# Score matmuls with the keys' low parts on 64 rows of the array, even and odd heads on different rows and banks

## The edit

The four matmuls with the keys' high part stay as they are, on 128 rows. The four with the low part now use the 64 rows that hold the high part of the head's queries (rows 0 to 63 for an even head, 64 to 127 for an odd one), so that the product of both low parts is no longer computed. They come first, all four, then the four on 128 rows; before, the two alternated. The scores of heads 0 and 2 now lie in one PSUM bank and those of 1 and 3 in the other (before: 0 and 1, 2 and 3). The number of matmuls and of weight loads is the same.

```diff
+        def s_of(head):
+
+            return s_ps[:, 2 * (head % 2) + head // 2, :]
...
+                keys = slice(b * P, (b + 2) * P)
+
                 for head in range(UNIT_HEADS):
-                    for part in (1, 0):
-                        ins = nc.tensor.matmul(s_ps[:, head, :], qu[:, UNIT_HEADS * g + head, token_cols(b)],
-                                               kk[:, g // 2, part, b * P:(b + 2) * P], start=part == 1, stop=part == 0)
+                    high = slice(HD * (head % 2), HD * (head % 2) + HD)
+                    nc.tensor.matmul(s_of(head), qu[high, UNIT_HEADS * g + head, token_cols(b)],
+                                     kk[high, g // 2, 1, keys], start=head < 2, stop=False, skip_group_check=True)
+                for head in range(UNIT_HEADS):
+                    ins = nc.tensor.matmul(s_of(head), qu[:, UNIT_HEADS * g + head, token_cols(b)],
+                                           kk[:, g // 2, 0, keys], start=False, stop=True, skip_group_check=True)
                 ins.then_inc(scores_ready, 1)
...
                     ins = nc.vector.tensor_tensor_reduce(
-                        out=prob[:, k, head, :], in0=s_ps[:, head, :], in1=mask[:, b, :],
+                        out=prob[:, k, head, :], in0=s_of(head), in1=mask[:, b, :],
```

## What the kernel has to compute

```python
N_HEADS, N_KV_HEADS, HEAD_DIM, BLOCK = 16, 2, 64, 128
q = rope(q.reshape(b, t, N_HEADS, HEAD_DIM), positions)
k = rope(k.reshape(b, t, N_KV_HEADS, HEAD_DIM), positions)
# queries of a block of 128 against the keys of the block before and of their own
logits = jnp.einsum('bqkgd,bskd->bkgqs', qblk, kblk).astype(jnp.float32) * scale
logits = jnp.where(valid, logits, -jnp.inf)
m = jnp.maximum(jnp.max(logits, axis=-1, keepdims=True), sink)
p = jnp.exp(logits - m)
```

## The kernel as it stood

| | |
|---|---|
| time, median of 3 runs | 308.91 us (307.8 to 308.95) |
| the profiled execution's own time | 308.5 us |
| its span on the slowest core | 306.7 us |
| cores' spans | 303.8 to 306.7 us |
| TensorE matmul busy | 291.7 us (95%), 1653 instructions |
| TensorE weight loads busy | 255.5 us (83%), 1653 instructions |
| VectorE busy | 229.5 us (75%) |
| ScalarE busy | 171.8 us (56%) |
| TensorE on the chain that ended last | 83% |

### Profiler output for the unedited kernel

How to read it: one execution, slowest core, us unless ns; L and a number is a source line. 1 busy time by engine, 2 the same in 40 slices (tenths; PEclk the granted TensorE clock), 3 DMA queues, 4 the chain that set the end, 5 groups by cost and what they waited for, 6 DMA issues and landing times.

```text
span 306.7 us, 4358 instructions; the slowest of 8 cores (303.8 to 306.7 us)
## 1 busy us (share of the span) xinstructions
PE 291.7 (95%) x1653; PEld 255.5 (83%) x1653; DVE 229.5 (75%) x391; ACT 171.8 (56%) x291; POOL 4.4 (1%) x18
## 2 busy tenths in 40 slices
PE   5589999989999999999999999999999999999992
PEld 4479887979999998999998888888888888888881
DVE  1377969899989898898989999996544557556615
ACT  3445454546696577768686867695455334533420
POOL 1000000000000000000000000000000000000001
PEclk9969999999999999999999999999999999999998
DMA  6973665651744454444344463448946556464003
GB/s 148 281 273 141 201 213 166 205 180 33 240 141 157 170 167 173 155 142 137 137 139 138 143 240 131 173 142 266 268 153 223 182 190 222 137 191 153 0 0 138
DMA packets 8660, 51.29 MB, mean 167 GB/s; under 512 B 1344, under 2 KB 1600, under 8 KB 3008
## 3 DMA queue, kind: packets, MB, share of 16 engines
q1 hardware_dynamic: 8640, 51.02, 51.1%
HBM read 49.96 MB, written 1.05 MB: 166 GB/s over the span
## 4 chain that ended last, share of the span: by engine, by line
PE 83%; DVE 8%; DMA 3%; ACT 2%; issue 2%; SPq 1%; DVEq 0%; POOLq 0%; POOL 0%; ACTq 0%
PE ring_ps L338 31%; PE ring_ps L329 20%; PE ring_ps L315 13%; PE side_ps L338 7%; DMA x_rows<-x 3%; DVE w_lo L746 3%; PE side_ps L446 2%; PE side_ps L432 2%; PE side_ps L421 2%; DVE att L743 1%; PE ring_ps L389 1%; PE ring_ps L383 1%; DVE qu L746 1%; PE side_ps L370 1%; DVE h_both L746 1%
## 5 line engine op out<-in xcount | busy, mean ns | idle before, releaser
L746 DVE TENSOR_TENSOR w_lo<-w_raw,w_hi 128x1024 fp32r<-128x1024 f32 x90 | 109.3, 1220 | 27.9 <-ACT w_hi L546 27.4
L546 ACT ACTIVATE w_hi<-w_raw 128x1024 fp32r<-128x1024 f32 x90 | 93.8, 1055 | 64.4 <-PE ring_ps L338 39.8
L329 PE MATMUL ring_ps<-h_both,w_hi 128*128 128x512 f32 x192 | 69.3, 398 | 0.0
L338 PE MATMUL ring_ps<-w_hi,h_both 128*128 128x512 f32 x192 | 60.0, 390 | 0.0
L329 PE MATMUL ring_ps<-h_both,w_lo 128*128 128x256 f32 x192 | 49.8, 280 | 0.0
L315 PE MATMUL ring_ps<-h_both,w_hi 128*128 128x258 f32 x256 | 46.1, 282 | 0.0
L338 PEld LDWEIGHTS ring_ps<-w_hi,h_both 128*128 128x128 f32 x192 | 36.0, 188 | 7.5
L329 PEld LDWEIGHTS ring_ps<-h_both,w_hi 128*128 128x128 f32 x192 | 35.8, 188 | 6.5
L315 PEld LDWEIGHTS ring_ps<-h_both,w_hi 128*128 128x128 f32 x256 | 39.4, 188 | 0.3
L338 PE MATMUL ring_ps<-w_lo,h_both 128*128 128x512 f32 x96 | 37.4, 389 | 0.0
L329 PEld LDWEIGHTS ring_ps<-h_both,w_lo 128*128 128x128 f32 x192 | 36.3, 189 | 1.3
(11 more groups left out here) (110 smaller groups left out, 383.2 us busy)
## 6 DMA issues: line engine op xcount, KB each, us to landing
w_raw<-weights SPq DMA_DIRECT2D x44, 1024.0 KB, 6.0
w_raw<-weights SPq DMA_DIRECT2D x2, 512.0 KB, 9.7
x_rows<-x SPq DMA_DIRECT2D x2, 512.0 KB, 10.8
out<-zc SPq DMA_DIRECT2D x4, 256.0 KB, 2.3
zc<-x SPq DMA_DIRECT2D x1, 512.0 KB, 3.3
prob<-g_post SPq DMA_DIRECT2D x1, 512.0 KB, 8.0
mask<-masks SPq DMA_DIRECT2D x1, 384.0 KB, 11.8
rope<-tables SPq DMA_DIRECT2D x1, 192.0 KB, 12.1
```

Source lines behind the costliest of these rows:

```text
L329: ins = nc.tensor.matmul(dst, w, moving, start=kt == 0 and n == 0, stop=kt == KT - 1 and n == 1)
L338: ins = nc.tensor.matmul(dst, left[:, kt, cols], w[:, a, :], start=kt == 0 and n == 0, stop=kt == KT - 1 and n == 2)
L546: return nc.scalar.activation(dst, src, ACT.Copy)
L746: return nc.vector.tensor_tensor(dst, a, b, ALU.subtract)
```

## Expected

TensorE was taken to set the pace from 73 us on. From 308.91 us, 1.7 us saved by overlap less 0.8 us for row-count switches gave 0.9 us off: likeliest 308.1 us, within 306.9 to 309.6.

## On the chip

The kernel needs nearly the same time, 0.28% more.

| | before | after |
|---|---|---|
| time, median of 22 runs each | 308.09 us (307.46 to 308.95) | 309.00 us (308.43 to 310.14) |
| ratio after / before | | 1.0028, 95% interval 1.0019 to 1.0037 |
| the profiled execution's own time | 308.5 us | 308.47 us |
| its span on the slowest core | 306.7 us | 306.7 us |
| matmul busy / weight load busy | 291.7 / 255.5 us | 290.9 / 251.9 us |

The change makes the kernel slower by 0.28%, 0.9 us. The two profiled executions happen to have the same span: the one after reached the convolution's stage 0.77 us earlier (66.83 against 67.60 us), and lost that lead in the stage. The start scatters by more than that: in the profiled executions of the four kernels under Experiments the stage begins between 67.06 and 68.02 us. So the comparison is made inside the stage.

What follows compares the result with a forecast made beforehand.

Steps and rivals of the forecast that it cites:

- 1.7 us gained by overlap: Score matmuls, seven steps from 73 us on: low matmuls paired on different row halves save at most 7 x 0.24 us.
- 0.8 us lost at the changes of row count: Score matmuls, seven steps: two switches a step between 128 and 64 rows, about 0.06 us each.
- TensorE bounds the stage: From 73 us on, the chain is unbroken matmuls at clock 1.00; VectorE, 18.84 of 20 us busy, is not on it.
- nothing else on the chain changes: Chain outside the overlap and the row-count switches: no further change beyond the net 0.9 us off.
- The gain of 0.24 us a step: Each step's scores: four low matmuls fill two slots instead of four if different row halves run at once.
- the price of a change of row count: Each switch between 128 and 64 rows, twice a step: about 60 ns, an estimate without a row of its own.
- The ceiling: Each row-count switch: if the array must empty, at most the hidden part of a matmul shows, 282 - 119 = 163 ns.
- The rival named: Scores: halves do not overlap, each switch shows in full, 2.6 us more, 311.5 us; slower by over 0.5%: chance 0.11.

Runs made afterwards that it cites:

- the four kernels under Experiments: Changed kernel with low matmuls on 128 rows (ratio 1.0004), four row-count changes a step (1.0106), all low matmuls on the same 64 rows (1.0107), or low matmuls twice (1.0073).

## Review

### Why the prediction was wrong

The forecast was 0.9 us less (0.3%), from 1.7 us gained by overlap and 0.8 us lost at the changes of row count. Measured is 0.9 us more: 309.00 against 308.09 us.

- **That TensorE bounds the stage, from 73 us on, was right.** After the change the chain there is still an unbroken run of matmuls at a granted clock of 1.00, and VectorE stays off it. The clause that nothing else on the chain changes was off by 0.2 us (see the sum below).
- **The gain of 0.24 us a step was right in size.** It was to come from two matmuls on different halves of the rows running at once. They start 2 to 4 ns apart, and with all four low matmuls put on the same half a step took 230 ns longer. The Trainium skill (TensorE: Matmul & The Clock Gate, Part 3: Packing small matmuls) gives about 4 ns between the starts of packed tiles; this trace agrees.
- **The step that failed is the price of a change of row count.** It was put at 60 ns, an estimate without a row, and called at most 163 ns, the part of a matmul that pipelining hides (282 ns from start to end less 119 ns from start to start). It is 197 ns: with four changes a step instead of two, and the same matmuls, a step took 393 ns more, and the kernel 311.83 us. The ceiling was wrong because it counted one thing only. A change does two: nothing of the new row count starts for some 90 ns (320 ns to the next start behind a 512-column matmul, where 231 is usual), and then the first weight load, which ordinarily runs behind the matmul ahead, stands in the open for some 105 ns (the first matmul on 128 rows is followed after 223 ns, where 118 is usual). The first part alone would have stayed under the ceiling. The split into these two parts is read from the starts of loads and matmuls; no run removed one part alone. One row speaks for the second part: in one step of the kernel before, all on 128 rows, the first load began only 31 ns ahead of its matmul, and the next matmul followed after 193 ns instead of 118. What TensorE does in the first part stays open. The Trainium skill (TensorEngine Tiling, Key Properties) says that a change of tiling mode drains the engine. The 90 ns without a start fit that, but the trace doesn't show it: it has the first matmul of the new row count start some 70 ns before the end of the one ahead, and these ends are modelled.
- **The main cause, then:** two changes of the row count cost 0.385 us a step (with all four low matmuls on the same half, so that nothing overlaps, the starts of a step add up to 1561 ns, and to 1176 before the change), and the two overlapped pairs give back 0.230. So a step's scores go from 0.95 to 1.10 us on TensorE's chain. That neither the new order nor the new banks are to blame is shown by the kernel with the same new order and banks but 128 rows throughout: 308.57 us beside 308.35 before, ratio 1.0004 (0.9992 to 1.0016).
- **The sum with the right price.** Seven steps at 0.385 - 0.230 us are 1.1 us more, where the prediction had 0.9 us less. Read step by step, the traces give 0.148 + 0.079 + 0.155 + 0.157 + 0.150 + 0.151 + 0.157 = 1.00 us. (In the second of them the kernel before already had a gap of 75 ns between its first two score matmuls, 193 ns instead of 118, so the change costs only 79 ns there.) Of this some 0.2 us is given back outside the scores, by the matmuls of the weight units behind them, which follow each other a little faster, and the stretch is longer by 0.78 us; measured on 22 runs each are 0.9 us, ratio 1.0028 (1.0019 to 1.0037).
- **The rival named, that the halves do not overlap and each change costs the full 163 ns, was wrong in its mechanism** and right only in its direction: the halves overlap, and a change costs more than the 163 ns. (Its 2.6 us also count eight steps where the sum counts seven; with seven it is 2.3 us.)
- **That 309.00 us lies inside the range given, 306.9 to 309.6, is luck.** The forecast started from 308.91 us, the median of three runs; the median of 22 is 308.09, 0.8 us lower. A range as wide, laid from there, would have ended at 308.8 us.

### What to carry to other kernels

Running two 64-row matmuls at once saves one matmul's slot per pair (0.118 us at 256 columns), but going from 128 rows to 64 and back costs 0.39 us, so by these numbers it pays only from four such pairs between two changes on (0.39 / 0.118 = 3.3). The kernel that did its four low matmuls twice in a row has four such pairs: its starts add up to 1565 ns a step. Twelve matmuls on 128 rows would take 231 + 12 x 118 = 1647 ns, an estimate from the rows of the kernel before, as that kernel was not run; so four pairs would win 0.08 us a step. Group the 64-row work before counting any gain, and price each change of row count at what these runs show: 0.09 us without a start and 0.105 us of a weight load that nothing hides. Here the saving of two slots, 0.230 us, was barely more than one change of row count, 0.19 us, and it takes two changes to get it.

### What else the runs showed of the hardware

In a gap-free stream the 512-column matmuls of the unit behind the scores are not evenly spaced: in the kernel before, the second to the eighth take 224 to 240 ns to the next start, and the unit's sixteen matmuls 2.81 us. Behind the 64-row group of the changed kernel they take 229 to 231 ns, and the sixteen 2.78 us. With the 48 matmuls that come next on the chain (5.711 instead of 5.723 us), this gives back some 0.05 us in most steps. With four changes of row count a step the faster sixteen came in every other of the later steps, and with all low matmuls on the same rows in none. Which condition decides it stays open; over the stage it comes to some 0.2 us, beside 1.00 us in the scores.
